# A two-layer recurrent decoder step: the end scalings of layer one and the sample-state updates of layer two are placed elsewhere

**Trace summary.** The page is one execution under the profiler, slowest core; times in us unless marked ns, Lnnn a source line. Parts: engine busy times, 40 slices in busy tenths (PEclk is TensorE's granted clock), DMA queues, the critical chain, the costliest instruction groups (busy, mean ns, idle before and its releaser), DMA issues.

```text
span 1944.2 us, 43041 instructions
## 1 busy us (share of the span) xinstructions
PE 1780.6 (92%) x18633; PEld 1677.4 (86%) x18633; DVE 1027.1 (53%) x1486; ACT 768.8 (40%) x1027; POOL 142.0 (7%) x178
## 2 busy tenths in 40 slices
PE   7999878899999999989998877777799999999997
PEld 6999875899999999987886767765499999999997
DVE  4476765544433444455887546643834442444444
ACT  4353354354412223334455235542436541222343
POOL 1042550000000000300000000001110000000000
PEclk8999989899999999999999858887899999999999
DMA  4322241333332233420221200010043232233321
GB/s 128 87 66 55 55 110 31 98 109 88 101 93 65 86 90 91 116 67 23 76 66 55 67 3 4 4 26 24 12 114 109 86 103 82 71 89 94 93 66 58
DMA packets 235550, 139.05 MB, mean 72 GB/s; under 512 B 4688, under 2 KB 230352, under 8 KB 235408
## 3 DMA queue, kind: packets, MB, share of 16 engines
q1 hardware_dynamic: 227824, 117.25, 20.9%
q0 software_dynamic: 4704, 15.46, 3.2%
q10 hardware_dynamic: 2880, 4.21, 0.6%
HBM read 128.74 MB, written 8.16 MB: 70 GB/s over the span
## 4 chain that ended last, share of the span: by engine, by line
PE 79%; DVE 10%; ACT 5%; issue 3%; POOL 1%; DMA 1%; ACTq 0%; SPq 0%; DVEq 0%; POOLq 0%
PE ps L343 62%; PE ps L2312 2%; PE ps L2306 1%; PE ps L1601 1%; ACT w_head L307 1%; DVE w_rest L312 1%; PE ps L1835 1%; PE ps L2321 1%; POOL mix L957 1%; PE ps L1066 1%; PE ps L1853 1%; PE ps L1142 1%; DVE x_split L2003 1%; PE ps L1872 1%; PE ps L2588 1%
## 5 line engine op out<-in xcount | busy, mean ns | idle before, releaser
L343 PE MATMUL ps<-x_split,w_head 128*128 128x272 f32 (+1 forms) x5472 | 928.7, 292 | 32.2 <-DVE x_split L2003 10.5
L343 PEld LDWEIGHTS ps<-x_split,w_head 128*128 128x128 f32 x5472 | 786.2, 191 | 52.4 <-issue 34.8
L343 PE MATMUL ps<-x_split,w_rest 128*128 128x272 f32 (+2 forms) x2736 | 572.3, 291 | 0.0
L307 ACT ACTIVATE w_head<-w_raw 128x1024 fp32r<-128x1024 f32 (+1 forms) x206 | 228.2, 1108 | 593.6 <-PE ps L343 576.2
L343 PEld LDWEIGHTS ps<-x_split,w_rest 128*128 128x128 f32 x2736 | 434.2, 192 | 0.0
L312 DVE TENSOR_TENSOR w_rest<-w_raw,w_head 128x1024 fp32r<-128x1024 f32 (+1 forms) x206 | 268.5, 1303 | 183.8 <-ACT w_head L307 183.7
L343 PE MATMUL ps<-hidden_split,w_head 128*128 128x272 f32 x1408 | 233.2, 287 | 0.0
L343 PEld LDWEIGHTS ps<-hidden_split,w_head 128*128 128x128 f32 x1408 | 198.0, 188 | 0.0
L343 PE MATMUL ps<-hidden_split,w_rest 128*128 128x272 f32 x704 | 145.3, 287 | 0.0
L1432 DVE TENSOR_TENSOR hT<-hT,ps 128x544 f32<-128x544 f32 (+1 forms) x40 | 28.9, 721 | 161.1 <-PE ps L343 161.1
L343 PEld LDWEIGHTS ps<-hidden_split,w_rest 128*128 128x128 f32 x704 | 110.1, 188 | 0.0
(11 more groups left out here) (446 smaller groups left out, 2070.8 us busy)
## 6 DMA issues: line engine op xcount, KB each, us to landing
w_raw<-in_w_ffn_gate SPq DMA_DIRECT2D x44, 512.0 KB, 3.7
w_raw<-in_w_ffn_up SPq DMA_DIRECT2D x44, 512.0 KB, 3.7
w_raw<-in_w_ffn_down SPq DMA_DIRECT2D x32, 704.0 KB, 4.7
w_raw<-in_w_in_even SPq DMA_DIRECT2D x29, 512.0 KB, 3.8
w_raw<-in_w_ple_gate SPq DMA_DIRECT2D x16, 512.0 KB, 4.0
w_raw<-in_w_out_even SPq DMA_DIRECT2D x8, 512.0 KB, 4.1
w_raw<-in_rw_wr SPq DMA_DIRECT2D x8, 512.0 KB, 4.1
w_raw<-in_rw_wk SPq DMA_DIRECT2D x8, 512.0 KB, 4.0
```

Of the source, the lines that this page charges most:

```text
L307: act.activation(wh[:, s, 0:kt * P], raw[:, s, 0:kt * P], ACT.Copy).then_inc(head_ok[s], 1)
L343: mm = pe.matmul(ps[:, 2 * s + h, 0:half.stop - half.start], w[:, s, k * P:(k + 1) * P], x[:, k, half], start=first and k == 0, stop=k == ...
```

**Starting point.**

| what | value |
|---|---|
| time, median of 3 runs | 1948.87 us |
| the profiled execution's own time | 1946.39 us |
| its span | 1944.2 us |
| mean granted clock of TensorE, as a share of full speed | 0.934 |
| TensorE busy | 1780.6 us (92%) |
| VectorE busy | 1027.1 us (53%) |
| ScalarE busy | 768.8 us (40%) |
| GpSimd busy | 142.0 us (7%) |
| head of a weight slab (L307, ScalarE), mean of one | 1108 ns |
| rest of a weight slab (L312, VectorE), mean of one | 1303 ns |
| idle time of TensorE ahead of the score products (L1066) | 8.1 us, ended by VectorE at L984 |

**Task.**

```python
# layer one, per chunk of 64 tokens and per head
b = jnp.cumsum(gi, axis=2)
scores = einsum('bhtc,bhsc,bhtsc->bhts', qi, ki, decay)
o = (einsum('bhts,bhsv->bhtv', scores, vi)
     + einsum('bhtc,bhcv->bhtv', qi * jnp.exp(b), s))               # scaled queries
s_new = (jnp.exp(b_last[:, :, 0, :])[..., None] * s
         + einsum('bhsc,bhsv->bhcv', ki * jnp.exp(b_last - b), vi))  # scaled keys

# layer two, per token; the last state of every sample is an output
s = s * exp(lw_t) - s_kk * (kk_t * a_t) + v_t * k_t
on = ((o - mean) * rsqrt(var + GN_EPS)) * ln_w + ln_b
on = on + bonus
mix = (on * g) @ w_o
```

**Change tried.**

1. Layer one: the end scaling of a tile takes its turn among the factor steps (`factor_order`) and follows at units 17, 20, 22, 24, 26 and 27. VectorE waits there for the tile's score products. The key copies alternate between ScalarE (even tiles) and VectorE (odd tiles).
2. Layer two: the four products of the sample states and their updates move into units 0 to 3 of the output product, and the nine transposes into units 4 to 7 (`rows_in`). The masked values that the products read have two buffers instead of four. Half of the normalisation (tiles 0 to 3) moves into the last steps of the loop.

```diff
+        end_after = {17: 0, 20: 1, 22: 2, 24: 3, 26: 4, 27: 5}
...
-                if u >= 27:
-                    for kt in range(3 * (u - 27), 3 * (u - 27) + 3):
-                        act_ends(act, kt)
+                if u in end_after:
+                    act_ends(act, end_after[u])
...
-                if u >= 27:
-                    for kt in range(3 * (u - 27), 3 * (u - 27) + 3):
-                        dve_ends(dve, kt)
+                if u in end_after:
+                    dve_ends(dve, end_after[u])
...
+        factor_order, left = [], iter(range(len(steps)))
+        for u in range(len(even_units)):
+            factor_order += [("step", next(left)) for _ in range(steps_after.get(u, 0))]
+            factor_order += [("end", end_after[u])] if u in end_after else []
+        ee_of = {item: ee[:, m % 2, :] for m, item in enumerate(factor_order)}
...
         def dve_ends(dve, kt):
-            b, e = lg[:, kt, :], ee[:, kt % 2, :]
+            b, e = lg[:, kt, :], ee_of["end", kt]
             dve.wait_ge(*E3.act.at(f"eq{kt}"))
+            dve.wait_ge(*E3.pe.at(f"g{heads_of[kt][-1]}"))
...
         def key_rows_even(pe, j):
-                pe.wait_ge(*E4.act.at(f"kt{j - 2}"))
+                pe.wait_ge(*(E4.dve if j % 2 else E4.act).at(f"kt{j - 2}"))
...
         def dve_chunks(dve):
+            for j in range(1, KTILES, 2):
+                dve.wait_ge(*E4.pe.at(f"kt{j}"))
+                dve.tensor_copy(ktok[:, 0:4, j * P:(j + 1) * P], ps[:, 6, :].rearrange("p (c k) -> p c k", c=4))
...
-        vux2 = [quad[:, 2048 + 512 * k:2560 + 512 * k] for k in range(4)]
+        vux2 = [mix[:, 23392:23904], mix[:, 24832:25344]]
...
         def pe_late(pe):
-                if q in (2, 4, 6, 8):
-                    pe_new_states(pe, (q - 2) // 2)
...
         def act_late(act):
-            act.wait_ge(*O2.pe.at("ns3"))
...
-                if i in (2, 4, 6):
-                    act_state_rows(act, i // 2 - 1)
...
         def dve_late(dve):
-                if q in (2, 4, 6, 8):
-                    new_state(dve, q - 2)
-                    new_state(dve, q - 1)
+                for i in {7: (0,), 8: (1,), 9: (2, 3)}.get(q, ()):
+                    late_normal(dve, i)
...
         def o_ready(pe, k):
-            if k in (2, 4, 6):
-                pe_state_rows(pe, k // 2 - 1)
...
+        rows_in = {4: (0, 1), 5: (2, 3), 6: (4, 5, 6), 7: (7, 8)}
+
+        def states_between(pe, u):
+            if u < 4:
+                pe_new_states(pe, u)
+            for b in rows_in.get(u, ()):
+                pe_state_rows(pe, b)
...
         def pe_rw_o(pe):
-                between = (lambda: pe_state_rows(pe, u + 2)) if 1 <= u < KT - 1 else None
-                unit_products(pe, "rw_o", u // 2, u % 2, o_ready if u == 0 else None, between=between)
+                unit_products(pe, "rw_o", u // 2, u % 2, o_ready if u == 0 else None, between=lambda: states_between(pe, u))
...
         def act_rw_o(act):
-                if 1 <= u < KT - 1:
-                    act_state_rows(act, u + 2)
+                for b in rows_in.get(u, ()):
+                    act_state_rows(act, b)
...
         def dve_rw_o(dve):
                 ahead(dve_rest, dve, "rw_o", s, i, u >= KT - 2)
+                if u < 4:
+                    new_state(dve, 2 * u)
+                    new_state(dve, 2 * u + 1)
                 add_squares(dve, norm_f1, s, u)
```

More of the change, by code:

```diff
@@ L945, in trunk @@
         steps = [(kt, level) for kt in range(KTILES) for level in range(1, LEVELS + 1)]
-        def pool_scores(pool):
[L949 to L960, removed]
-                b, e = lg[:, kt, :], ee[:, kt % 2, :]
-                if kt >= 2:
-                    pool.wait_ge(*E3.dve.at(f"kh{kt - 2}"))
-                else:
[L965 to L970, removed]
@@ new lines, in trunk @@
+        factor_order, left = [], iter(range(len(steps)))
[3 more added lines that the diff above has]
+        ee_of = {item: ee[:, m % 2, :] for m, item in enumerate(factor_order)}
+        def pool_scores(pool):
+            for m, (kind, n) in enumerate(factor_order):
+                if m >= 2:
+                    before, i = factor_order[m - 2]
+                    pool.wait_ge(*E3.dve.at(f"qk{i}" if before == "step" else f"kh{i}"))
+                e = ee_of[kind, n]
+                if kind == "step":
+                    pool_step(pool, n, e)
+                else:
+                    pool_end(pool, n, e)
@@ new lines, in pool_step @@
+        def pool_step(pool, n, ee_n):
+            kt, level = steps[n]
+            if level == 1:
+                pool.wait_ge(*E2.dve.at(f"b{kt}"))
+            m = 1 << (level - 1)
+            b, e = halves_of(lg[:, kt, :], level), halves_of(ee_n, level)
+            mid = b[:, :, 0, m - 1:m].to_broadcast([P, span(level) // (2 * m), m])
+            pool.tensor_tensor(e[:, :, 0, :], mid, b[:, :, 0, :], ALU.subtract)
+            pool.tensor_tensor(e[:, :, 1, :], b[:, :, 1, :], mid, ALU.subtract).then_inc(*E3.pool.done(f"e{n}"))
@@ L972, in dve_factors, with pool_end @@
+        def pool_end(pool, kt, e):
+            b = lg[:, kt, :]
+            for lo, n, c in ((0, NCE, CE), (TP, NB, ST)):
+                bb = b[:, lo:lo + n * c].rearrange("p (n c) -> p n c", c=c)
+                ins = pool.tensor_tensor(e[:, lo:lo + n * c].rearrange("p (n c) -> p n c", c=c),
+                                         bb[:, :, c - 1:c].to_broadcast([P, n, c]), bb, ALU.subtract)
+            ins.then_inc(*E3.pool.done(f"eh{kt}"))
         def dve_factors(dve):
@@ L975, in dve_factors @@
             for n, (kt, level) in enumerate(steps):
-                e, z = halves_of(ee[:, n % 2, :], level), halves_of(qk[:, level - 1, :], level)
+                e, z = halves_of(ee_of["step", n], level), halves_of(qk[:, level - 1, :], level)
                 if (kt, level) == (2, 1):
@@ L1035, in act_scores @@
                 w = span(steps[n][1])
-                act.activation(ee[:, n % 2, 0:w], ee[:, n % 2, 0:w], ACT.Exp).then_inc(*E3.act.done(f"e{n}"))
+                e = ee_of["step", n][:, 0:w]
+                act.activation(e, e, ACT.Exp).then_inc(*E3.act.done(f"e{n}"))
                 yield
@@ L1040, in act_ends @@
             act.wait_ge(*E3.pool.at(f"eh{kt}"))
-            act.activation(ee[:, kt % 2, :], ee[:, kt % 2, :], ACT.Exp)
+            act.activation(ee_of["end", kt], ee_of["end", kt], ACT.Exp)
             act.activation(lg[:, kt, :], lg[:, kt, :], ACT.Exp).then_inc(*E3.act.done(f"eq{kt}"))
@@ L1105, in pe_chunks @@
                 pe.wait_ge(bank_free[s], used["w_out"][s])
-            pe.wait_ge(*E4.act.at(f"kt{KTILES - 1}"))
+            for taken, j in ((E4.act, KTILES - 2), (E4.dve, KTILES - 1)):
+                pe.wait_ge(*taken.at(f"kt{j}"))
             pe.wait_ge(*E3.dve.at(f"qh{KTILES - 1}"))
@@ L1228, in act_chunks @@
         def act_chunks(act):
-            for j in range(KTILES):
-                b0 = 4 + 2 * (j % 2)
+            for j in range(0, KTILES, 2):
                 act.wait_ge(*E4.pe.at(f"kt{j}"))
-                act.activation(ktok[:, 0:4, j * P:(j + 1) * P], ps[:, b0, :].rearrange("p (c k) -> p c k", c=4),
+                act.activation(ktok[:, 0:4, j * P:(j + 1) * P], ps[:, 4, :].rearrange("p (c k) -> p c k", c=4),
                                ACT.Copy)
@@ L1236, in act_chunks @@
                     mm = act.activation(ktok4[row_group(h):row_group(h) + TS, h // 4, r0:r0 + dk],
-                                        ps[0:TS, b0 + 1, r0:r0 + dk], ACT.Copy)
+                                        ps[0:TS, 5, r0:r0 + dk], ACT.Copy)
                 mm.then_inc(*E4.act.done(f"kt{j}"))
@@ L1281, in dve_chunks @@
         def dve_chunks(dve):
+            for j in range(1, KTILES, 2):
+                dve.wait_ge(*E4.pe.at(f"kt{j}"))
+                dve.tensor_copy(ktok[:, 0:4, j * P:(j + 1) * P], ps[:, 6, :].rearrange("p (c k) -> p c k", c=4))
+                for h in heads_of[j]:
+                    _, r0, dk = rows(h)
+                    mm = dve.tensor_copy(ktok4[row_group(h):row_group(h) + TS, h // 4, r0:r0 + dk],
+                                         ps[0:TS, 7, r0:r0 + dk])
+                mm.then_inc(*E4.dve.done(f"kt{j}"))
             for c in range(NCE):
@@ L2690, in pe_new_states @@
                     mm = pe.matmul(ps[64 * c:64 * c + 64, new_bank(p), :], kb_sample[r, i, c, :],
-                                   vux2[(2 * i + g) % 4][r, :], start=True, stop=True)
+                                   vux2[g][r, :], start=True, stop=True)
             mm.then_inc(*O2.pe.done(f"ns{i}"))
@@ L2707, in pool_masked_values @@
             for k in range(KT):
-                if k >= 4:
-                    pool.wait_ge(*O2.pe.at(f"ns{k // 2 - 2}"))
-                pool.tensor_tensor(vux2[k % 4].rearrange("p (b v) -> p b v", b=NB),
+                if k >= 2:
+                    pool.wait_ge(*O2.pe.at(f"ns{k // 2 - 1}"))
+                elif k == 1:
```

(14 more changed lines are left out.)

**Predicted.** TensorE, 92% busy, was taken to bound both stretches, waiting on short chains through other engines. Layer one saving 3 to 5 us and layer two losing 3 to 7 were said to cancel: about 1947 us, range 1935 to 1959.

**Effect.** Slower: a run takes 0.64% more time than it did.

The changed kernel takes 1960.6 us, the median of 5 runs from 1955.4 to 1963.15 us; the kernel before takes 1947.9 us beside it. The ratio is 1.0064, with a 95% interval from 1.0039 to 1.0089: slower by 0.6%. The profiled execution took 1955.4 us, with a span of 1953.6 us and a mean granted clock of 0.940.

A forecast was written before the change was run, and what follows sets the result against it.

The forecast's parts named there:

- what the seven output units give back: Layer two, later output units: moved update products and state rows make them 65 us instead of 44, 21 us given back.
- what layer two saves ahead of them: Layer two, normalisation loop and first output unit: 14 to 18 us saved by moving state work out.
- The first output unit: Layer two: it loses three state rows and half of its scaling, saving 6 to 8 us.
- The loop: Layer two, normalisation loop: the four state updates leave it, saving 8 to 10 us.
- Net: 3 to 5 us saved: Layer one: end scalings leave the gap of about 9.3 us but lengthen score cycles; 3 to 5 us saved net.
- the extra work in the cycle from one score job to the next: Layer one: scalings spread into the units lengthen each of three cycles by 1 to 1.5 us.
- The gap behind them: Layer one, after the last input products: about 9.3 us of waiting for six end scalings leaves; transposes still take some 8 us.
- The strongest way to slower: End scalings delay every score product by 3 us and output-unit waits are as long as reckoned: 1962 us.

The follow-up runs named there:

- the layer-two part alone: Only the second half of the change (layer two), on the kernel before, layer one untouched: 1958.4 us, ratio 1.0053.
- the layer-one part alone: Only the first half of the change (layer one), on the kernel before, layer two untouched: 1948.65 us, ratio 1.0002.

**Why the prediction was wrong.**

The forecast was 1947 us, no change, within 1935 to 1959 us: layer one was to save 3 to 5 us and layer two to lose 3 to 7 us. The kernel took 1960.6 us, 0.64% slower. The main cause is layer two: the state products and state transposes, moved between the products of the output units, made TensorE wait 11.1 us there for VectorE and ScalarE. With the layer-two part alone the kernel took 1958.4 us against 1948.56 before; with the same work placed so that neither wait arises it took 1948.19 us.

- **Right in mechanism, in part lucky in size: what the seven output units give back.** The forecast reckoned 65 us for the last seven of the eight output units, from a wait for VectorE ahead of each state product (put at 1.7 us, measured at 1.4) and a wait for ScalarE's copy ahead of a second transpose (put at 0.93 us, measured at 1.1). The trace has 66.0 us, of which TensorE is busy for 54.9; with both waits gone the stretch is 54.05 us, all of it busy. But the 44 us that it set against this began at a transpose in the middle of the second unit. The seven units took 47.35 us before, so 18.7 us were given back, not 21. The forecast's terms make 20.9 us if all nine transposes count as new (three times 1.1 + 1.7, nine times 0.87, five times 0.93); six of them, 5.2 us, stood in these units before. With three new ones and the right start the same terms give 63.0 us. Two slips nearly cancelled, so that 65 came within 1 us of the trace was in part luck.
- **Wrong in size: what layer two saves ahead of them.** The forecast had 14 to 18 us; the trace has 7.7. The first output unit gave 2.1 us (6 to 8 forecast): with the same misread end the unit seemed 24 us long before, and was 20.2. Without its three transposes it runs at VectorE's pace: from the fourth tile on, VectorE's split of a tile follows the one before after 2.8 us (1385.69, 1388.49, 1391.30, 1394.11). The loop gave 5.6 us (8 to 10 forecast). The updates left it, but half of the normalisation came into it, and with the updates gone ScalarE's exponential and its two table loads hold it up. The chain of waits of the changed kernel (start us, us, what) shows both; the two pieces of 1.28 us are the table loads:

```profile
1362.42 1.28 ACT L2855
...
1366.47 1.28 ACT L2870
...
1368.60 1.10 PE ps L2813 x2
...
1374.24 1.04 DVE mix L2907
```

  TensorE's variance product at 1368.60 waits 3.0 us, until the logarithm after the second table load is done, and the normalisations of two tiles (from 1374.24 on) stand ahead of the samples. In the traces of the layer-two part alone and of its two variants with other places in the output units, the same loop gave 2.7, 5.6 and 4.2 us. Layer two lost 11.0 us instead of 3 to 7.
- **Wrong: "Net: 3 to 5 us saved" in layer one.** With the layer-one part alone the kernel took 1.0002 of before (0.9985 to 1.0018). The mechanism was named, the extra work in the cycle from one score job to the next, but it was put at 1 to 1.5 us for each of three cycles and cost 1.9, 2.5 and 2.5 us, 6.9 in all. VectorE takes some 2.3 us for one scaling, and it stands ahead of factor steps that the next job needs: in the last cycle the remaining five factor steps begin 12.0 us after the score job's last step (252.84 against 240.83) where it was 10.2 us (248.51 against 238.29), and lose more on the way. With the scalings of five tiles taken behind the last job, the cycles were as long as before, which shows that they were the cause. The forecast had also read the last job as starting at 256.26, 4.9 us after the product before it; that is the job's last step, and TensorE was busy for 3.73 of those us.
- **Missed: the clock.** The two last input units took 14.5 us instead of 12.1, since they began at half the clock (see the end); the forecast had no term for it. The gap behind them did shrink, from 15.5 us between the last input product and the chunks to 9.1 us, by 6.4 us; the forecast's own figures, 15.1 us that become some 8, give about 7. In the kernel before, the longest wait of TensorE in this gap (us in total, times, longest) ended with a copy of keys on ScalarE, which stood behind the exponentials of the scalings:

```profile
PE ps L1089 <- ACT mix L1236: 8.4, 1, 8.4
```

  The Trainium skill, in "PSUM — Partial Sum Buffer", section "Engine vs sequencer instructions", says that the queues of ScalarE, VectorE and GpSimd are strictly first in, first out; the trace agrees: two key transposes were done near 270 us, and the first copy came at 277.6, right after the last exponential (277.07), although ScalarE had stood idle for 2.25 us ahead of 276.51.

The time lies above the range because the savings of both layers were taken too large, while the new waits were sized about right. The 1947 us don't follow from the forecast's own terms either: 3 to 5 us saved and 3 to 7 lost are, in the middle, 1 us lost, or 1950 us. The strongest way to slower that it named, 1962 us with every score product 3 us late and the waits in the output units as reckoned, came near the 1960.6 us, but by another split: the layer-one part alone cost 0.1 us, and layer two lost more than the 3 to 7 us forecast for it.

What stays open: the layer-one part with the scalings of five tiles moved behind the last score job reached the chunks 2.4 us sooner than before, counted from the fourth score job, and yet measured 1.0033 of before (1.0005 to 1.006), over times from 1939.2 to 1964.25 us, for which no cause was found. In one pair of traces the whole change lost 3.3 us in layer one, and the layer-one part alone 1.1 us; the times don't resolve such a difference.

**What to carry to other kernels.**

Work that is moved under a dense stretch of TensorE is hidden only if its hand-overs are: count, for each moved piece, when the engine that reads its bank will come to it, in that engine's own order, and place the next piece after that point. Here the same products and transposes made seven units last 66 us or 54 us, depending on where within the units they stood, and the kernel took 1958.4 or 1948.19 us. What is moved out of a gap and into a cycle between engines gains nothing if it lengthens the cycle by as much: look at the cycle's own length before and after.

**What the runs showed of the hardware.**

After sparse work ahead of the last step of the last score job, TensorE ran at its lower clock for some microseconds, and that cost about as much as the longer wait. In the changed kernel TensorE was busy for 1.44 of the 4.60 us ahead of that step, and the next 6.2 us ran at a granted clock of 0.50, 1.2 GHz; before, it was busy for 3.73 of 4.86 us and stayed at 1.00, 2.4 GHz. The waits in the job grew from 1.1 to 3.2 us, and the two input units behind it from 12.1 to 14.5 us. With the layer-one part alone TensorE was busy for 2.73 of the same 4.60 us, and the next 6.2 us ran at 0.73. The views are busy time by stretch (the stretch, its length, the busy time of TensorE, its weight loads, VectorE, ScalarE and GpSimd, the granted clock, the share of DMA, GB/s), the kernel before and then the changed one:

```profile
251.40:256.26 4.86, 3.73 (x102) 3.29 (x97) 3.24 (x6) 2.58 (x5) 3.81 (x7) 1.00 0.10 30
256.26:261.50 5.24, 5.24 (x53) 5.17 (x54) 4.79 (x6) 0.31 (x1) 2.15 (x2) 1.00 0.33 98
```

```profile
256.66:261.26 4.60, 1.44 (x35) 1.15 (x33) 3.19 (x6) 2.40 (x4) 3.54 (x6) 0.95 0.01 4
261.26:267.47 6.21, 6.21 (x38) 6.09 (x39) 5.69 (x8) 1.41 (x3) 2.15 (x2) 0.50 0.29 87
```

In the output units of the changed kernel, waits of 1.1 to 1.4 us among dense products left the clock at 1.00 over all 66 us; with the state products two input tiles later in their units and the transposes as they were, it was 0.97 over the same seven units.
